# A hybrid decoder step on eight cores: the attention's products over the values a unit later, with output, scales and the last unit's rounding moved

## Chip, cores and metric

The kernel runs on all 8 cores of one Trainium2 chip (trn2). The metric is device time in microseconds of the slowest core; the profile is that of the slowest core, core 7. Names used below: PE is TensorE, DVE is VectorE, ACT is ScalarE, POOL is GpSimd, SP the queue that issues most DMAs.

## What is computed

One layer of a decoder over a prompt of 2048 tokens (width 1024) and 8 single sampled tokens. Three head groups share an input projection: a gated convolution, a causal attention with forget gates (8 heads of 64, "FoX"), and a cross attention on 256 memory tokens. Each group is normalised, one projection mixes them, and a SwiGLU follows. The part that the change touches is the prompt's FoX attention and the first mixing products behind it:

```python
def fox_prompt(q, k, v, logf):
    c = jnp.cumsum(logf, axis=1)
    ...
        s = jnp.einsum('bqhd,bkhd->bhqk', qi, k).astype(jnp.float32) * scale
        s = s + cqi[..., :, None] - ck[:, :, None, :]
        p = jax.nn.softmax(jnp.where(mask, s, -jnp.inf), axis=-1)
        return jnp.einsum('bhqk,bkhd->bqhd', p.astype(v.dtype), v)
...
def mix_out(y_conv, y_fox, y_mem, out_norm_g, w_out):
    y = jnp.concatenate([_normalize(y_conv), _normalize(y_fox), _normalize(y_mem)], axis=-1)
    y = (y * out_norm_g.astype(jnp.float32)).astype(y_conv.dtype)
    return y @ w_out
```

## The kernel before

Each core owns 16 of every 128 tokens, 256 queries and one sampled token, and computes the keys and values of all 2048 tokens itself. Operands of products are split in two: ACT copies the high half (rounded), DVE subtracts it from the full value for the low half, and a product is three matmuls (high by high, high by low, low by high).

The FoX attention runs over 12 units k = 0 to 11: four pairs of heads n = k // 3, three parts each (`pair_of`, `part_of`). Part 0 is the first 128 queries by the first 1024 keys, part 1 the second 128 queries by the same keys, part 2 the second 128 queries by the last 1024 keys. A unit has two heads, e = 0 and 1. Its steps, each handed on by semaphores between engines, are:

- `scores` (PE, L1786): products of queries and keys into four banks of PSUM, once the unit before has had its exponentials taken;
- `top_of` (DVE, L1303): a mask is added (parts 0 and 2) and the maximum taken over 1024 columns, one head after the other;
- `expose` (ACT, L799): the exponential with the row sum, into one of three weight buffers;
- `turn_weights` (PE, L1809): eight transposes by head, in two groups of four, into two PSUM banks in turn (`turn_bank`). A group waits until ACT and DVE have read the group two turns earlier;
- `weights_high` (ACT, L822) and `weights_low` (DVE, L1317): the two halves of the turned weights out of those banks into `turned_weights(e)`, a buffer of 256 columns by block, of which part 0 takes the first 128 and parts 1 and 2 the second 128;
- `weigh` (PE, L1868): 24 products of values and turned weights. Part 0 has none of its own: part 1's take all 256 columns for both, part 2's take 128;
- by pair: `keys_high`/`keys_low` and `values_high`/`values_low` split the next 1024 keys or values; `offsets` and `scales_of` (DVE) make the softmax's scales, `turn_scales` (PE) turns them to rows, `rows_of_scales` (ACT) copies these, and `pair_out` (DVE, L1365) writes the pair's output into `y`.

Each engine runs its own list, written by hand as a loop over the units, strictly in that order. On PE a unit is: `turn_weights(k, 0)`, `weigh(k - 1, 1)`, in a part 0 `turn_scales` of the pair before, `scores(k + 1)`, `turn_weights(k, 1)`, `weigh(k, 0)` (L1948 to L1970). On DVE it is `weights_low(k, 0)`, the extras of the unit, `top_of(k + 1, 0)` and `(k + 1, 1)`, `weights_low(k, 1)`, further extras (L1428 to L1473). On ACT it is `weights_high(k, 0)`, extras, `weights_high(k, 1)`, `expose(k + 1, 0)` and `(k + 1, 1)` (L918 to L961).

Some of the mixing is threaded through: y's tiles of the convolution and memory groups (EARLY) have their squares summed (unit 5), turned to rows of roots (after unit 7) and are normalised by DVE in unit 8 (`normed`); `early_high`/`early_low` and `late_high`/`late_low` split y's tiles into `y_hi`, `y_lo`, which lie at `EARLY_Y` and `LATE_Y`; `tile_high`/`tile_low` split tiles of w_out. `mix(0)` stands on PE in the last unit, `mix(1)` to `mix(7)` behind the loop, then the late tiles and the SwiGLU's products.

## Time and profile before

| | us |
|---|---|
| median of 3 runs (lowest to highest) | 666.89 (665.12 to 668.67) |
| the profiled execution, its time | 665.04 |
| its span, slowest core (7); the others 649.8 to 659.4 | 663.5 |
| busy in the span: PE / DVE / ACT / POOL | 589.8 / 423.5 / 295.2 / 97.6 |
| mean granted clock of PE, core 7 | 0.959 |

The clock is given as a share of the full 2.4 GHz; its other level is 1.2 GHz, so a stretch with 0.80 spent 40% of its time at the lower one. Busy time of PE counts overlapping products once. In a timeline the number in brackets is how long the engine was idle before the row, and who ended that.

### The profile page before, as it was taken

Reading aid. Unit: us, or ns where it says so; the run is one execution under the profiler, and the core shown is the slowest. Engines: PE = TensorE matmul, PEld = TensorE weight load, DVE = VectorE, ACT = ScalarE, POOL = GpSimd, SP = SyncE. Lnnn points to the kernel's source line nnn. Section 1 sums busy time; section 2 is a strip of 40 time slices with the busy share of each in tenths; the row PEclk is TensorE's granted clock in tenths of the full one; section 3 lists DMA queues with packets and bytes.
Section 4 is the critical chain, followed back from the end, with each engine's and each line's share of the span. In section 5 each row is a group of like instructions: output and inputs, shape, how many; then the busy total and the mean of one; then the engine's idle time right before and its main releaser. Section 6 shows DMA issues by size and latency. Waiting matters only on the chain.

```text
span 663.5 us, 13301 instructions; the slowest of 8 cores (649.8 to 663.5 us)
## 1 busy us (share of the span) xinstructions
PE 589.8 (89%) x4765; PEld 566.0 (85%) x4765; DVE 423.5 (64%) x775; ACT 295.2 (44%) x534; POOL 97.6 (15%) x108
## 2 busy tenths in 40 slices
PE   3898999977999999996878787898999999999994
PEld 3897997977899989885767676797999999999993
DVE  4787646363655856465767588886677667664552
ACT  5538443143131430255665468564454444444430
POOL 0102025344414354400000000000100000000000
PEclk9899899999899999999778689998999999999998
DMA  8999393736355443208000310262555555556601
GB/s 215 296 304 254 109 287 116 201 96 191 105 165 192 159 128 118 81 2 95 2 0 2 143 48 11 88 192 94 160 203 205 175 184 175 170 178 200 181 20 64
DMA packets 38802, 93.01 MB, mean 140 GB/s; under 512 B 13074, under 2 KB 19234, under 8 KB 37314
## 3 DMA queue, kind: packets, MB, share of 16 engines
q1 hardware_dynamic: 33922, 74.73, 37.9%
q0 software_dynamic: 4816, 17.43, 8.8%
q8 instruction: 39, 0.64, 0.4%
q14 instruction: 25, 0.20, 0.1%
HBM read 89.51 MB, written 2.65 MB: 139 GB/s over the span
## 4 chain that ended last, share of the span: by engine, by line
PE 54%; DVE 17%; issue 11%; DMA 9%; ACT 4%; POOL 4%; DVEq 1%; POOLq 0%; SPq 0%; ACTq 0%
PE ps L1600 14%; PE ps L1601 14%; PE ps L1602 14%; DMA on_chip_plain<-cache_k,on_chip_page_at 4%; DVE on_chip_split L1036 4%; PE ps L1802 3%; DMA on_chip_plain<-cache_v,on_chip_page_at 2%; PE ps L1816 2%; PE ps L1883 2%; POOL on_chip_plain L573 2%; DVE on_chip_split L1325 2%; DVE on_chip_split L1043 2%; ACT on_chip_split L835 1%; DMA on_chip_plain<-x_keys 1%; DVE on_chip_plain L1151 1%
## 5 line engine op out<-in xcount | busy, mean ns | idle before, releaser
L1600 PE MATMUL ps<-on_chip_split 128*128 128x258 f32 (+3 forms) x1232 | 356.0, 289 | 35.6 <-DVE on_chip_split L1043 19.2
L1601 PE MATMUL ps<-on_chip_split 128*128 128x258 f32 (+3 forms) x1232 | 352.3, 286 | 0.0
L1602 PE MATMUL ps<-on_chip_split 128*128 128x258 f32 (+3 forms) x1232 | 351.8, 286 | 0.0
L1600 PEld LDWEIGHTS ps<-on_chip_split 128*128 128x128 f32 x1232 | 236.7, 192 | 39.7 <-issue 39.3
L1601 PEld LDWEIGHTS ps<-on_chip_split 128*128 128x128 f32 x1232 | 237.2, 193 | 0.0
L1602 PEld LDWEIGHTS ps<-on_chip_split 128*128 128x128 f32 x1232 | 236.5, 192 | 0.0
L1043 DVE TENSOR_TENSOR on_chip_split<-on_chip_plain,on_chip_split 128x1024 fp32r<-128x1024 f32 (+1 forms) x92 | 109.9, 1201 | 60.0 <-ACT on_chip_split L689 59.5
L689 ACT ACTIVATE on_chip_split<-on_chip_plain 128x1024 fp32r<-128x1024 f32 (+1 forms) x92 | 93.6, 1033 | 38.4 <-PE ps L1602 35.8
L541 POOL TENSOR_TENSOR on_chip_roots<-on_chip_roots,on_chip_minus_half 128x2 f32<-128x2 f32 (+2 forms) x14 | 13.2, 942 | 417.9 <-DVE on_chip_roots L1550 213.5
L573 POOL TENSOR_TENSOR on_chip_plain<-on_chip_plain 128x512 f32<-128x512 f32 x34 | 42.7, 1257 | 30.9 <-ACT on_chip_sample_top L769 11.5
L1816 PE MATMUL ps<-on_chip_ident,on_chip_plain 128*128 128x128 f32 x192 | 29.3, 297 | 17.3 <-DVE on_chip_split L1325 15.7
L1816 PEld LDWEIGHTS ps<-on_chip_ident,on_chip_plain 128*128 128x128 f32 x192 | 22.5, 151 | 24.2 <-issue 24.2
L670 ACT ACTIVATE on_chip_plain<-ps 128x256 f32<-128x256 f32 (+1 forms) x10 | 3.9, 385 | 82.5 <-PE ps L1632 82.5
L1311 DVE TENSOR_REDUCE on_chip_plain<-ps 128x1 f32<-128x1024 f32 x24 | 29.0, 1223 | 14.3 <-PE ps L1806 12.6
L1036 DVE SCALAR_TENSOR_TENSOR on_chip_split<-on_chip_plain,on_chip_gains,on_chip_split 128x256 fp32r<-128x256 f32 x72 | 36.5, 577 | 1.9 <-ACT on_chip_split L661 1.9
L1883 PE MATMUL ps<-on_chip_split 128*66 128x160 f32 (+15 forms) x384 | 37.3, 257 | 0.0
L1883 PEld LDWEIGHTS ps<-on_chip_split 128*66 128x66 f32 x384 | 35.9, 156 | 0.0
L1151 DVE TENSOR_REDUCE on_chip_plain<-on_chip_plain 128x16 f32<-128x1024 f32 x16 | 19.5, 1220 | 24.2 <-POOL on_chip_plain L573 23.5
L661 ACT ACTIVATE on_chip_split<-on_chip_plain,on_chip_gains 128x256 fp32r<-128x256 f32 x72 | 29.7, 498 | 6.2 <-DMA on_chip_plain<-x_keys 6.2
L835 ACT ACTIVATE on_chip_split<-ps 128x512 fp32r<-128x512 f32 (+1 forms) x48 | 23.4, 524 | 19.0 <-PE ps L1816 15.9
L993 ACT ACTIVATE on_chip_split<-on_chip_plain 128x258 fp32r<-128x258 f32 x22 | 9.3, 421 | 50.6 <-DVE on_chip_plain L1574 50.6
L1325 DVE TENSOR_TENSOR on_chip_split<-ps,on_chip_split 128x512 fp32r<-128x512 f32 (+1 forms) x48 | 26.7, 595 | 7.6 <-ACT on_chip_split L835 7.3
(247 smaller groups left out, 562.1 us busy)
## 6 DMA issues: line engine op xcount, KB each, us to landing
on_chip_plain<-w_ff SPq DMA_DIRECT2D x44, 512.0 KB, 4.4
on_chip_plain<-w_own SPq DMA_DIRECT2D x16, 512.0 KB, 8.6
on_chip_plain<-x_keys SPq DMA_DIRECT2D x8, 1024.0 KB, 7.0
on_chip_plain<-key_rows SPq DMA_DIRECT2D x16, 512.0 KB, 9.3
on_chip_plain<-w_down SPq DMA_DIRECT2D x16, 512.0 KB, 3.7
on_chip_plain<-w_out SPq DMA_DIRECT2D x8, 512.0 KB, 4.9
on_chip_plain<-w_down SPq DMA_DIRECT2D x8, 384.0 KB, 3.5
on_chip_plain<-w_v SPq DMA_DIRECT2D x1, 2048.0 KB, 13.3
```

Of the source, the lines that this page charges most:

```text
L573: pool.tensor_tensor(to, to, by, ALU.mult).then_inc(s.item_made, 1)
L661: done = act.activation(h_of(r)[0][:, k, :], x_of(r)[:, k, :], ACT.Copy, scale=gain_of(r, k))
L689: act.activation(ring_hi(i)[:, 0:k, :], raw[i % RAW][:, 0:k, :], ACT.Copy).then_inc(s.t_hi, 1)
L835: act.activation(turned_weights(e)[0][:, 4 * g:4 * g + 4, at:P * (part > 0) + P], ps[:, turn_bank(u), :].rearrange("p (b c) -> p b c", b=4 ...
L1036: done = dve.scalar_tensor_tensor(out=lo[:, k, :], in0=x_of(r)[:, k, :], scalar=gain_of(r, k), in1=hi[:, k, :].bitcast(F32), op0=ALU.mult, ...
L1043: dve.tensor_tensor(ring_lo(i)[:, 0:k, :], raw[i % RAW][:, 0:k, :], ring_hi(i)[:, 0:k, :].bitcast(F32), ALU.subtract).then_inc(s.t_lo, 1)
L1325: dve.tensor_tensor(to, ps[:, turn_bank(u), :].rearrange("p (b c) -> p b c", b=4)[:, :, skip:], hi.bitcast(F32), ALU.subtract).then_inc(s. ...
L1600: pe.matmul(out, w_hi, x_hi, start=first and k == 0, stop=False)
L1601: pe.matmul(out, w_hi, x_lo, start=False, stop=False)
L1602: mm = pe.matmul(out, w_lo, x_hi, start=False, stop=last and k == n - 1)
L1816: mm = pe.transpose(ps[:, bank, P * b:P * (b + 1)], weights[a % 3][:, P * (4 * g + b):P * (4 * g + b + 1)], ident[:])
L1883: mm = pe.matmul(ps[0:VM, PV + e, to], vs[:, j, mine], ws[:, j, at:2 * P], start=part == 1 and turns == 0, stop=part == 2 and turns == 3 * ...
```

## The change

On PE, `scores(k + 1)` follows `turn_weights(k, 0)` at once; the scales of the pair before are turned behind it, and the products over the values come after `turn_weights(k, 1)` and are those of the unit before. Part 2's e = 1 products of a pair come two units late, in the part 1 of the next pair. To keep part 2's weights apart for so long, they move for the first three pairs out of `turned_weights` into the places where `y_hi` and `y_lo` come to lie later (`weights_at`); the waits of `weights_high` and the start of `early_high` are altered accordingly. On DVE, `pair_out` moves from ahead of the maxima to behind `weights_low(k, 1)` of the same unit, and part 2's values likewise. On ACT, part 2's values are rounded a unit later, squares move behind the exponentials, and `early_high` and `late_high` move to the end of the loop. In the last unit both engines split the values, the rest of the early tiles, two late tiles and a second tile of w_out ahead of that unit's turned weights; `mix(0)` moves behind the loop. Lines that are left out are marked.

```diff
+        def weights_at(k, e):
+            if part_of(k) == 2 and pair_of(k) < FH // 2 - 1:
+                at = (EARLY_Y, LATE_Y)[e]
+                return halves(at, HALF_BLOCKS, P), halves(at + HALF_BLOCKS * P, HALF_BLOCKS, P)
+            some = slice(P * (part_of(k) > 0), P * (part_of(k) > 0) + P)
+            return tuple(v[:, :, some] for v in turned_weights(e))
...
@@ ScalarE, weights_high @@
                         act.wait_ge(s.weighed, weighed_at(n - 1, 0, e) if n else MEM_ITEMS)
-                    elif part == 1 and n:
+                    elif part == 2 and n == FH // 2 - 1:
+                        act.wait_ge(s.weighed, weighed_at(n, 0, e))
+                    elif part == 2 and n:
                         act.wait_ge(s.weighed, weighed_at(n - 1, 1, e))
-                    elif part == 2:
-                        act.wait_ge(s.weighed, weighed_at(n, 0, e))
...
-                        act.activation(turned_weights(e)[0][:, 4 * g:4 * g + 4, at:P * (part > 0) + P],
+                        act.activation(weights_at(k, e)[0][:, 4 * g:4 * g + 4, skip:],
...
@@ ScalarE, late_high @@
-                    mixed_square(k)
...
@@ ScalarE, the loop over units @@
+                    if k == UNITS - 1:
+                        values_high(n, 1)
                     weights_high(k, 0)
...
                     if part == 1:
                         if n + 1 < FH // 2:
                             keys_high(n + 1, 0)
-                        values_high(n, 1)
                     if part == 2:
                         act.wait_ge(s.offset, n + 1)
                         act.activation(offset[:, n % 2, 2:4, :], offset[:, n % 2, 0:2, :], ACT.Exp).then_inc(s.offset_exp, 1)
                         if n + 1 < FH // 2:
+                            values_high(n, 1)
                             keys_high(n + 1, 1)
...
-                    if part == 2 and n:
+                    if k == UNITS - 1:
                         act.wait_ge(s.y_head, 1 + n)
-                        act.wait_ge(s.y_sum, 1)
+                        mixed_square(LATE[n - 1])
+                    if k == UNITS - 1:
                         late_high(LATE[n - 1])
-                    if k == EARLY_ROWS_AT + 2:
+                    if k == UNITS - 2:
+                        act.wait_ge(s.weighed, weighed_at(n - 1, 1, 1))
                         early_high(EARLY[:2])
-                    if k == EARLY_ROWS_AT + 3:
-                        early_high(EARLY[2:])
-                    if k >= UNITS - 2:
-                        tile_high(EARLY_T + k - UNITS + 2)
+                        tile_high(EARLY_T)
                     weights_high(k, 1)
                     if k + 1 < UNITS:
                         expose(k + 1, 0)
                         expose(k + 1, 1)
+                    if part == 2 and 0 < n < FH // 2 - 1:
+                        act.wait_ge(s.y_head, 1 + n)
+                        act.wait_ge(s.y_sum, 1)
+                        mixed_square(LATE[n - 1])
+                    if k == UNITS - 2:
+                        early_high(EARLY[2:])
+                        late_high(LATE[0])
+                        late_high(LATE[1])
+                        tile_high(EARLY_T + 1)
...
@@ VectorE, the loop over units @@
+                    if k == UNITS - 1:
+                        early_low(EARLY[2:])
+                        late_low(LATE[0])
+                        late_low(LATE[1])
+                        values_low(n, 1)
+                        tile_low(EARLY_T + 1)
                     weights_low(k, 0)
                     if part == 0 and n:
                         keys_low(n, 1)
                     if part == 2:
-                        values_low(n, 1)
-                    if k == 1:
-                        pair_out_mem()
-                    elif part == 1:
-                        pair_out(n - 1)
-                    if part == 2:
                         offsets(n)
...
-                    if k == UNITS - 1:
-                        early_low(EARLY[2:])
...
-                    if part == 0 and n >= 2:
-                        late_low(LATE[n - 2])
...
                     if part == 1 and n + 1 < FH // 2:
                         keys_low(n + 1, 0)
+                    if k == 1:
+                        pair_out_mem()
+                    elif part == 1:
+                        pair_out(n - 1)
...
                     if part == 2:
                         scales_of(n)
+                        if k + 1 < UNITS:
+                            values_low(n, 1)
                     if k == UNITS - 2:
                         early_low(EARLY[:2])
-                    if k >= UNITS - 2:
-                        tile_low(EARLY_T + k - UNITS + 2)
+                        tile_low(EARLY_T)
...
@@ TensorE, weigh @@
-                    hi, lo = turned_weights(e)
+                    hi, lo = turned_weights(e) if part == 1 else weights_at(k, e)
...
-                            at = RUN * j + P * (part == 2)
-                            to = slice(at + P * (part == 2), OWN + P * (part == 2))
-                            mm = pe.matmul(ps[0:VM, PV + e, to], vs[:, j, mine], ws[:, j, at:2 * P],
+                            to = slice(RUN * j + 2 * P * (part == 2), OWN + P * (part == 2))
+                            mm = pe.matmul(ps[0:VM, PV + e, to], vs[:, j, mine], ws[:, j, RUN * j:],
...
@@ TensorE, the loop over units @@
                     turn_weights(k, 0)
-                    if k:
-                        weigh(k - 1, 1)
                     if k == 0:
                         weigh_mem(1, 0)
                         weigh_mem(1, 1)
+                    if k + 1 < UNITS:
+                        scores(k + 1)
+                    else:
+                        weigh(k - 1, 0)
+                        weigh(k - 1, 1)
+                    if k == 0:
                         turn_scales_mem()
                     elif part_of(k) == 0:
                         turn_scales(pair_of(k) - 1)
-                    if k + 1 < UNITS:
-                        scores(k + 1)
                     turn_weights(k, 1)
-                    if k == UNITS - 1:
-                        mix(0)
-                    weigh(k, 0)
+                    if k and k + 1 < UNITS:
+                        weigh(k - 1, 0)
+                        if part_of(k) or pair_of(k) == FH // 2 - 1:
+                            weigh(k - 1, 1)
+                    if part_of(k) == 1 and 0 < pair_of(k) < FH // 2 - 1:
+                        weigh(k - 2, 1)
...
+                mix(0)
+                weigh(UNITS - 1, 0)
                 mix(1)
                 weigh(UNITS - 1, 1)
```

## Rows read from the trace of the kernel before

**Rows 1.** The page's first line, slowest core.
```profile
span 663.5 us, 13301 instructions; the slowest of 8 cores (649.8 to 663.5 us)
```

**Rows 2.** Busy time of each engine by stretch; columns stand in the first line.
```profile
core 7: us, PE busy (x) PEld busy (x) DVE busy (x) ACT busy (x) POOL busy (x), PEclk, DMA share, GB/s
304.70:334.85 30.15, 23.46 (x188) 19.47 (x188) 20.25 (x30) 19.15 (x35) 0.00 (x0) 0.89 0.31 43
334.85:366.30 31.45, 25.21 (x198) 21.82 (x198) 22.52 (x43) 18.53 (x33) 0.00 (x0) 0.84 0.01 1
366.30:401.66 35.36, 29.01 (x216) 25.33 (x216) 24.14 (x48) 19.41 (x35) 1.36 (x1) 0.81 0.24 90
401.66:418.94 17.28, 14.15 (x118) 11.77 (x118) 14.88 (x31) 13.84 (x25) 0.00 (x0) 0.90 0.20 63
418.94:432.36 13.42, 10.79 (x119) 10.44 (x119) 10.97 (x25) 5.97 (x13) 0.00 (x0) 1.00 0.18 43
432.36:663.50 231.14, 216.97 (x1782) 215.43 (x1779) 146.40 (x232) 101.39 (x148) 3.44 (x3) 0.98 0.50 158
```

**Rows 3.** Timeline of DVE, units 8 to 11: start, us, line, form, [idle before].
```profile
398.58 0.30 DVE L1310 TENSOR_TENSOR ps<-ps,on_chip_plain 128x128 f32<-128x128 f32 x1 [0.67 <-PE ps L1806]
...
401.66 1.01 DVE L1325 TENSOR_TENSOR on_chip_split<-ps,on_chip_split 128x512 fp32r<-128x512 f32 x2
402.59 0.15 DVE L1348 TENSOR_TENSOR on_chip_plain<-on_chip_plain 128x4 f32<-128x4 f32 x1
...
404.88 1.22 DVE L1296 TENSOR_TENSOR on_chip_split<-on_chip_plain,on_chip_split 128x1024 fp32r<-128x1024 f32 x1
406.01 0.48 DVE L1383 SCALAR_TENSOR_TENSOR on_chip_split<-on_chip_plain,on_chip_gains,on_chip_split 128x258 fp32r<-128x258 f32 x1
...
407.82 2.36 DVE L1311 TENSOR_REDUCE on_chip_plain<-ps 128x1 f32<-128x1024 f32 x2 [0.99 <-PE ps L1806]
410.10 1.01 DVE L1325 TENSOR_TENSOR on_chip_split<-ps,on_chip_split 128x512 fp32r<-128x512 f32 x2
...
413.56 0.41 DVE L1370 TENSOR_TENSOR on_chip_plain<-ps,on_chip_plain 64x256 f32<-64x256 f32 x1
...
415.86 0.30 DVE L1310 TENSOR_TENSOR ps<-ps,on_chip_plain 128x128 f32<-128x128 f32 x1 [0.26 <-DVE on_chip_plain L1372]
...
420.13 0.87 DVE L1383 SCALAR_TENSOR_TENSOR on_chip_split<-on_chip_plain,on_chip_gains,on_chip_split 128x258 fp32r<-128x258 f32 x2
420.92 1.22 DVE L1043 TENSOR_TENSOR on_chip_split<-on_chip_plain,on_chip_split 128x1024 fp32r<-128x1024 f32 x1
```

**Rows 4.** Timeline of PE, units 9 to 11: start, us, line, form, [idle before].
```profile
402.49 1.06 PE L1816 MATMUL ps<-on_chip_ident,on_chip_plain 128*128 128x128 f32 x8 [1.60 <-DVE on_chip_split L1325]
403.31 1.64 PE L1883 MATMUL ps<-on_chip_split 128*66 128x128 f32 x24
404.80 0.87 PE L1850 MATMUL ps<-on_chip_ident,on_chip_plain 128*128 128x128 f32 x6
405.60 0.96 PE L1802 MATMUL ps<-on_chip_split 64*128 64x512 f32 x6
...
410.92 1.23 PE L1816 MATMUL ps<-on_chip_ident,on_chip_plain 128*128 128x128 f32 x8 [2.19 <-DVE on_chip_split L1325]
...
420.74 2.47 PE L1883 MATMUL ps<-on_chip_split 128*66 128x256 f32 x24
```

**Rows 5.** Timeline of ACT in unit 9: an exponential and a copy.
```profile
400.41 1.11 ACT L807 ACTIVATE on_chip_plain<-ps,on_chip_plain 128x1024 f32<-128x1024 f32 x1 [0.38 <-DVE on_chip_plain L1311]
...
406.25 1.05 ACT L873 ACTIVATE on_chip_split<-on_chip_plain 128x1024 fp32r<-128x1024 f32 x1
```

**Rows 6.** Busy time by stretch around one fall of the clock; columns as above.
```profile
333.50:336.50 3.00, 1.40 (x18) 1.34 (x18) 2.67 (x7) 2.51 (x5) 0.00 (x0) 1.00 0.00 0
336.50:343.50 7.00, 7.00 (x47) 6.09 (x47) 3.06 (x7) 2.69 (x5) 0.00 (x0) 0.51 0.00 0
343.50:347.00 3.50, 1.58 (x14) 0.98 (x10) 2.83 (x3) 2.26 (x5) 0.00 (x0) 1.00 0.00 0
```

More of the change, by code:

```diff
@@ L833, in weights_high @@
                         skip = HD * g if part != 1 else 0
-                        at = P * (part > 0) + skip
-                        act.activation(turned_weights(e)[0][:, 4 * g:4 * g + 4, at:P * (part > 0) + P],
+                        act.activation(weights_at(k, e)[0][:, 4 * g:4 * g + 4, skip:],
                                        ps[:, turn_bank(u), :].rearrange("p (b c) -> p b c", b=4)[:, :, skip:], ACT.Copy).then_inc(s.turn_act, 1)
@@ L965, in _ @@
                 mixed_square(LATE[3])
-                act.activation(y_hi[LATE[3]], y[:, LATE[3], :], ACT.Copy, scale=gains[:, 2, LATE[3]:LATE[3] + 1]).then_inc(s.y_hi, 1)
+                late_high(LATE[3])
                 tile_high(EARLY_T + 3)
@@ L1322, in weights_low @@
                         skip = HD * g if part != 1 else 0
-                        at = P * (part > 0) + skip
-                        to, hi = (v[:, 4 * g:4 * g + 4, at:P * (part > 0) + P] for v in reversed(turned_weights(e)))
+                        to, hi = (v[:, 4 * g:4 * g + 4, skip:] for v in reversed(weights_at(k, e)))
                         dve.tensor_tensor(to, ps[:, turn_bank(u), :].rearrange("p (b c) -> p b c", b=4)[:, :, skip:], hi.bitcast(F32), ALU.subtract).then_inc(s.turn_dve, 1)
```

## Prediction

> **What bounds the kernel now.** I read the views from the outside in. The span first [rows 1]: the profiled execution took 665.04 us, its slowest core's span is 663.5, so 1.5 lie around it; it stands 1.85 below the median of 666.89. Then busy time by stretch [rows 2]. The change touches only the attention over the prompt, 304.70 to 432.36. After it TensorE is busy 217 of 231 us with the DMA engines at 0.50: a stage bound by products, which a head start passes through unchanged. In the attention nothing is full: from 366.30 to 401.66 PE is busy 29 of 35.4 us, and that at a granted clock of 0.81, DVE 24, ACT 19. So it is a loop of waits.
>
> The loop is read in DVE's and PE's order of time. A mark L_k is the start of DVE's second subtraction of unit k (L1325, e = 1). The edges of [rows 2] are L2 (334.85), L5, L8, L10 and 432.36, the start of mix(2). From L8 [rows 3, 4]: subtraction 401.66, 0.83 later PE turns unit 9 (402.49), then products of unit 8 (403.31, 1.49), turned scales (0.80), scores 405.60, DVE's maxima 407.82, next subtraction 410.10: 8.44 us, one link ending the wait of the next. DVE waited 0.99 for the scores, PE waited 1.60 and 2.19 for DVE. The 2.29 us of products and scales stand between turn and scores, though scores needs neither. One unit on, DVE did the pair's output (413.56 to 415.86, 2.30) before maxima whose scores were in.
>
> **The change part by part.** Terms: two subtractions 0.93 each; keys' or values' low half 1.13 (404.88 to 406.01); maxima 3.08 with masks (398.58 to 401.66), 2.28 without (part 1's); output 2.30 [rows 3]; the scale arithmetic 1.0 (402.59, over before 403.9), and 0.6 for the similar but shorter offsets; turn 0.82 to 1.0, scores 2.2 to DVE's start, products 2.4 (256 columns) or 1.5 (128) [rows 4]; one exponential 1.2 with its sum read, one copy 0.95 to 1.05 [rows 5].
>
> Scores ahead of the products. The bare loop is 0.83 + 1.0 + 2.2 + 3.08 = 7.1 us, or 6.3 into a part 1. Products (per pair 2 x 2.4 + 2 x 1.5), scales and the second turn move under DVE's maxima. That cover then runs out: DVE becomes the longest in two of three units.
>
> Unit of a part 0 (k = 3, 6, 9): DVE 0.93 + scale arithmetic 1.0 + values 1.13 + 0.93 + keys 1.13 + maxima 2.28 = 7.4. ACT binds a little later: scores end about 4.8 after the mark, scales 5.6, two copies of scale rows and values' high half to 7.3, two weight copies to 8.15, exponential to 9.3; the next turn, due at 8.6, starts near 9.3. Unit 3 also adds two sums of squares (0.8), unit 9 one (0.4). I take 8.35 and 7.8. Unit 6 starts with the turned sums of squares: DVE waits for PE's products of unit 4 (2 x 2.4, to about 10.9 after L4) and 1.3 more, so 9.9.
>
> Unit of a part 1 (4, 7, 10): the loop, with scores held by the second exponential that ACT ends late: 7.85, 7.9, 8.1. The output left this unit.
>
> Unit of a part 2 (5, 8): DVE 0.93 + keys 1.13 + output 2.30 + 0.93 + offsets 0.6 + maxima 3.08 = 9.1 (values' low half left it). PE in it: 1.0 + 2.1 + 1.0 + 4.8 = 8.9 plus 0.8 of waiting: its products end 10.9 after the mark and the next turn starts 1.0 late, which part 0's DVE sum absorbs. Unit 8 adds the early groups' normalisation (1.4), now on DVE's bound: 10.5.
>
> By stretch against [rows 2]: units 3 to 5: 8.35 + 7.85 + 9.1 = 25.3 for 31.45 (-6.1). Units 6 to 8: 9.9 + 7.9 + 10.5 = 28.3 for 35.36 (-7.1). Units 9 and 10: 15.9 for 17.28 (-1.4). Units 0 to 2: scores(1) passes the turned memory scales, and DVE's values and memory output pass behind, but PE has no products to fill with and scores(2) still waits for the keys: 27.7 for 30.15 (-2.4).
>
> The last unit costs. After L10 DVE now does 0.93, output 2.30, two early rounds 0.8, a tile 1.14 (420.92, its 1.22 less the overlap with the next), two more rounds 0.8, two late 0.8, values 1.13, a tile 1.14 = 9.0 us before the first subtraction of unit 11. PE has the turn to 1.8 and both products of unit 10 to 6.6, then waits: the second turn needs the bank, 9.7. Then 1.0 + mix(0) 1.5 + product 1.5 + mix(1) 1.5 + product 1.5 + scales 0.7 = 17.4 to mix(2), for 13.42: +4.0. What DVE did early (tile, rounds) isn't needed earlier: after 432.36 the pair's output still waits for the scale rows.
>
> Edits at nothing. The divided third part: same columns and instructions, 128 in place of a 256 stride; bounded by ACT's and DVE's copies of such blocks, 0 to 0.1 each way on 12 copies, none on the bound of a unit. Its new wait (products of the pair before, e = 1) has ACT's weight copies, exponentials and then the turn behind it, but that product ends in the unit of part 1, over 3 us earlier; if that cover went, a unit would grow by the 1.5 product. ACT's values' copy (1.05) waits behind the offsets' exponential, whose cover is DVE's maxima. Moved squares (0.4 each) lie after the exponentials. SP's loads of w_out and POOL's root keep their semaphores, which come earlier.
>
> Sum: -2.4 - 6.1 - 7.1 - 1.4 + 4.0 = -13.0, all at the full clock. The clock is the term the trace can't fix. In [rows 2] the lost shares (0.11, 0.16, 0.19, 0.10) are 2 x 16.8 = 34 us at 1.2 instead of 2.4 GHz. In [rows 6] it fell after 3 us in which PE was busy 1.40, and stayed for 7.0; after 3.5 us with 1.58 it didn't fall. With scores moved, PE's gaps shrink from 1.6 to 2.2 us [rows 4] per unit to about 0.8 to 1.7, so falls should be rarer, not gone; the last unit has a gap of 3.1. Bounds: no fall (0, with some 2 us more from the first units), and the 34 us as now, of which half, 17, would lengthen PE's work, about 6 of it with no DVE slack beside it. I take 8 us at the low level, 4 lost: nearer the low end, since DVE's units have 1 to 1.5 us of slack. So -9: 665.04 - 9 = 656.0, or 657.9 from the median; forecast 657.
>
> The Trainium skill, "TensorE: Matmul & The Clock Gate", Part 1, holds that the throttled state is the default and activity lifts it. Fewer gaps would then mean no falls, and the sum would be -13 and the first units' 2. [Rows 6] agree only in part: two stretches of like activity ended differently.
>
> **The rivals.** (a) The clock holds: -13.0 - 2 = -15, 650 from the profiled run; for it the filled gaps, against it the 3.1 us gap and the thin part 0 and 1 units. It is what the page's rule above gives.
> (b) The products become the bound at 1.2 GHz: part 2's 4.8 us become 9.6, past the mark by 5.8 instead of 1.0, and part 0 can absorb some 2. Three pairs lose 3 each: -13 + 9 = -4, 661 to 663.
> (c) Slower: the last unit. Its place is DVE's queue ahead of unit 11's subtraction, its price 4.0, and 3 more if PE's clock falls in the 3.1 us gap, over mix(0) to the scales. It decides if the loop gains under 7: if ACT's order (exponentials behind scale rows and values) holds the units, so that only the output's move counts (0.9 in units 4, 7, 10: 2.6), the time is 665.0 - 2.6 + 7 = 669.4.
> (d) It doesn't reach the end: the stage after is held by weights, not by the attention. 0.50 of the DMA engines and 217 busy of 231 speak against it; 665.
>
> **How the numbers follow.** Forecast 0.50, (a) 0.20, (b) 0.18, (c) 0.08, (d) 0.04. About 0.5% (3.3 us) is what a measurement of this kernel can tell from no change. Faster takes the forecast, (a) and over half of (b): 0.80; same the rest of (b) and (d): 0.12; slower (c): 0.08. The range leaves out (c) and the far end of (a): 649 to 665; the forecast's own range is 653 to 661.
>
> **What would show it.** L2 to L10 near 69 us instead of 84.1; DVE's idle before maxima gone in parts 0 and 2; products (L1883) after the second turn; scores starting 1 us after the first turn; L10 to mix(2) near 17 us with PE waiting some 3 us for DVE before unit 11's second turn; PEclk above 0.9 in each stretch; the stage from mix(2) to the end unchanged at 231. Wrong would make it: PEclk at 0.8 with products as the releaser of DVE's maxima; exponentials of ACT (L807's line) as the releaser of the turn in every unit; or a new wait of ACT's weight copies on products in the middle of the loop.

## The result, and the profile after

The changed kernel takes 658.12 us, median of 4 runs from 657.04 to 658.20; the kernel before, run beside it, has 666.00. The ratio is 0.9856 with a 95% interval of 0.9811 to 0.9900, and on two later chips 0.9825 (0.9751 to 0.9899) and 0.9839 (0.9810 to 0.9867). (The ratio compares undisturbed executions alone and need not be the quotient of the two medians.) The forecast was 657 with a range of 649 to 665: faster, as forecast, by 7 to 13 us of some 666 (the interval of the ratio). The profiled execution of after took 658.2 us where before's took 665.04, so 6.8 us are to be found between the two traces.

The page's first line and the busy times of the engines, against [rows 1]:

```profile
span 656.7 us, 13293 instructions; the slowest of 8 cores (648.6 to 656.7 us)
...
PE 584.3 (89%) x4765; PEld 560.8 (85%) x4765; DVE 423.7 (65%) x775; ACT 292.9 (45%) x534; POOL 97.8 (15%) x108
```

No engine has less to do: PE 584.3 for 589.8, DVE 423.7 for 423.5, ACT 292.9 for 295.2. What was gained is waiting, and time that the kernel before spent at the low clock. The same six stretches as in [rows 2], by the same marks, on the slowest core, which is core 7 again:

```profile
core 7: us, PE busy (x) PEld busy (x) DVE busy (x) ACT busy (x) POOL busy (x), PEclk, DMA share, GB/s
307.57:335.70 28.13, 21.53 (x141) 17.22 (x142) 19.29 (x30) 17.74 (x34) 0.00 (x0) 0.82 0.33 46
335.70:361.50 25.80, 22.49 (x207) 19.51 (x206) 22.45 (x43) 16.98 (x32) 0.00 (x0) 0.93 0.01 2
361.50:389.88 28.38, 24.68 (x224) 21.16 (x223) 23.36 (x48) 19.51 (x36) 1.36 (x1) 0.94 0.35 112
389.88:405.45 15.57, 12.86 (x132) 11.01 (x129) 13.66 (x24) 12.16 (x23) 0.00 (x0) 1.00 0.23 69
405.45:422.88 17.43, 14.55 (x142) 13.93 (x143) 14.49 (x35) 8.19 (x16) 0.00 (x0) 0.90 0.20 63
422.88:656.70 233.82, 218.22 (x1782) 216.67 (x1780) 145.40 (x229) 101.47 (x148) 3.44 (x3) 0.97 0.51 154
```

From the first turn to mix(2) the time fell from 127.66 to 115.31, by 12.35 us. Two things took 5.55 of it back: the attention began 2.87 us later (307.57 for 304.70), in code that the change doesn't touch, and the stage behind it took 233.82 for 231.14. In units 3 to 5 DVE is now busy 22.45 of 25.80 us, where it was 22.52 of 31.45.

How the loop runs now, in the timelines of PE and then DVE from the mark L8, against [rows 4] and [rows 3] (columns as there):

```profile
390.89 1.04 PE L1834 MATMUL ps<-on_chip_ident,on_chip_plain 128*128 128x128 f32 x8
391.86 0.98 PE L1820 MATMUL ps<-on_chip_split 64*128 64x512 f32 x6
...
393.93 0.87 PE L1868 MATMUL ps<-on_chip_ident,on_chip_plain 128*128 128x128 f32 x6
395.35 1.06 PE L1834 MATMUL ps<-on_chip_ident,on_chip_plain 128*128 128x128 f32 x8 [0.56 <-ACT on_chip_plain L859]
396.17 3.03 PE L1900 MATMUL ps<-on_chip_split 128*66 128x128 f32 x47
```

```profile
389.88 1.01 DVE L1342 TENSOR_TENSOR on_chip_split<-ps,on_chip_split 128x512 fp32r<-128x512 f32 x2
...
393.82 1.22 DVE L1314 TENSOR_TENSOR on_chip_split<-on_chip_plain,on_chip_split 128x1024 fp32r<-128x1024 f32 x1
394.95 0.42 DVE L1468 TENSOR_TENSOR on_chip_plain<-on_chip_plain 128x258 f32<-128x258 f32 x1
395.29 2.35 DVE L1329 TENSOR_REDUCE on_chip_plain<-ps 128x1 f32<-128x1024 f32 x2
397.56 1.01 DVE L1342 TENSOR_TENSOR on_chip_split<-ps,on_chip_split 128x512 fp32r<-128x512 f32 x2
```

Scores start 0.97 us after the first turn where it was 3.1, the products stand behind the second turn, and DVE goes from keys and sums into the maxima without the wait for scores that [rows 3] had at 407.82. The unit takes 7.68 us for 8.44, on this core without time at the low clock in either kernel.

The last unit pays, as DVE's and PE's timelines from L10 show:

```profile
405.45 1.28 DVE L1342 TENSOR_TENSOR on_chip_split<-ps,on_chip_split 128x512 fp32r<-128x512 f32 x2
...
410.90 1.68 DVE L1400 SCALAR_TENSOR_TENSOR on_chip_split<-on_chip_plain,on_chip_gains,on_chip_split 128x258 fp32r<-128x258 f32 x4
412.49 1.22 DVE L1319 TENSOR_TENSOR on_chip_split<-on_chip_plain,on_chip_split 128x1024 fp32r<-128x1024 f32 x1
413.63 1.22 DVE L1061 TENSOR_TENSOR on_chip_split<-on_chip_plain,on_chip_split 128x1024 fp32r<-128x1024 f32 x1
414.76 1.01 DVE L1342 TENSOR_TENSOR on_chip_split<-ps,on_chip_split 128x512 fp32r<-128x512 f32 x2
```

```profile
406.28 1.36 PE L1834 MATMUL ps<-on_chip_ident,on_chip_plain 128*128 128x128 f32 x8 [2.99 <-DVE on_chip_split L1342]
407.79 5.91 PE L1900 MATMUL ps<-on_chip_split 128*66 128x256 f32 x48 [0.15 <-DVE on_chip_plain L1389]
415.59 1.06 PE L1834 MATMUL ps<-on_chip_ident,on_chip_plain 128*128 128x128 f32 x8 [1.89 <-DVE on_chip_split L1342]
```

DVE reaches unit 11's first subtraction 9.3 us after L10, and PE's second turn waits for it. The 48 products before it took 5.91 us, not 4.8: PE had stood still for 2.99 us, and part of them ran at the low level. That ate PE's wait for DVE (1.89 in place of the 3.1 forecast) and cost nothing more: on all cores of three profiles of after, L10 to L11 is 12.5 us, with 3.4 to 6.7 us at the low level in it.

One slowest core isn't the whole picture, so the marks were read on all eight cores. On the mean of the cores the attention (first turn to the last turned scales) took 123.3 us before and 114.1 after, 9.2 less and not 12.35, because before's core 7 was its own slowest: L2 to L10 is 84.1 there and 78.4 to 82.8 on the other seven (mean of all 80.4), after 69.6 to 70.2 on all. The time to the first turn is 300.25 us on the mean of the cores before, and 304.4, 300.3 and 300.3 in three profiles of after. The late start belonged to the one execution.

### The profile page after: what moved, and what is told of

It reads as the page before. It is cut to its first block, busy times and chain, and to the rows that moved or that the text cites. A ratio compares the mean times of both kernels' runs of the same rounds, so it can differ in the third digit from the quotient of the medians.

```text
span 656.7 us, 13293 instructions; the slowest of 8 cores (648.6 to 656.7 us)
## 1 busy us (share of the span) xinstructions
PE 584.3 (89%) x4765; PEld 560.8 (85%) x4765; DVE 423.7 (65%) x775; ACT 292.9 (45%) x534; POOL 97.8 (15%) x108
## 3 DMA queue, kind: packets, MB, share of 16 engines
q0 software_dynamic: 4816, 17.43, 9.2%
HBM read 89.51 MB, written 2.65 MB: 140 GB/s over the span
## 4 chain that ended last, share of the span: by engine, by line
PE 52%; DVE 15%; DMA 12%; issue 9%; POOL 5%; ACT 4%; DVEq 1%; SPq 0%; POOLq 0%; ACTq 0%
PE ps L1618 13%; PE ps L1619 13%; PE ps L1620 13%; DMA on_chip_plain<-cache_k,on_chip_page_at 5%; DVE on_chip_split L1054 4%; PE ps L1900 3%; POOL on_chip_plain L583 3%; PE ps L1820 3%; DMA out_conv<-on_chip_plain 3%; PE ps L1834 2%; DMA on_chip_plain<-cache_v,on_chip_page_at 2%; POOL on_chip_plain L564 2%; DVE on_chip_plain L1169 2%; DMA on_chip_plain<-w_own 1%; DMA on_chip_plain<-x_keys 1%
## 5 line engine op out<-in xcount | busy, mean ns | idle before, releaser
L1618 PE MATMUL ps<-on_chip_split 128*128 128x258 f32 (+3 forms) x1232 | 356.4, 289 | 35.7 <-DVE on_chip_split L1061 20.3
L1061 DVE TENSOR_TENSOR on_chip_split<-on_chip_plain,on_chip_split 128x1024 fp32r<-128x1024 f32 (+1 forms) x92 | 109.9, 1200 | 61.4 <-ACT on_chip_split L699 60.9
L1900 PE MATMUL ps<-on_chip_split 128*66 128x160 f32 (+15 forms) x384 | 32.7, 244 | 0.2 <-DVE on_chip_plain L1389 0.2
L1900 PEld LDWEIGHTS ps<-on_chip_split 128*66 128x66 f32 x384 | 31.9, 143 | 0.5 <-issue 0.5
L844 ACT ACTIVATE on_chip_split<-ps 128x512 fp32r<-128x512 f32 (+1 forms) x48 | 23.0, 520 | 13.4 <-PE ps L1834 10.5
```

The source lines that it names most:

```text
L1061: dve.tensor_tensor(ring_lo(i)[:, 0:k, :], raw[i % RAW][:, 0:k, :], ring_hi(i)[:, 0:k, :].bitcast(F32), ALU.subtract).then_inc(s.t_lo, 1)
L1618: pe.matmul(out, w_hi, x_hi, start=first and k == 0, stop=False)
L1900: mm = pe.matmul(ps[0:VM, PV + e, to], vs[:, j, mine], ws[:, j, RUN * j:], start=part == 1 and turns == 0, stop=part == 2 and turns == 3 * ...
```

## The experiments

All readings are from profiled executions, means of the eight cores, in us; "stage after" is from the last turned scales to the end. A fall is a stretch in which PE's clock stood at 1.2 GHz; "with 3.4 us" means so long at that level. The ratio is to the kernel before on the same chip, with its 95% interval.

| kernel | ratio (interval) | attention | L2 to L10 | L10 to L11 | stage after |
|---|---|---|---|---|---|
| before | 1 | 123.3 | 80.4 | 8.5 | 232.6 |
| after | 0.9856 (0.9811 to 0.9900) | 114.1 | 69.8 | 12.5 | 234.3 |
| after_again | 0.9825 (0.9751 to 0.9899) | 114.8 | 69.8 | 12.5 | 234.8 |
| after_third | 0.9839 (0.9810 to 0.9867) | 114.7 | 70.1 | 12.5 | 234.5 |
| e1_scores_first | 0.9938 (0.9901 to 0.9974) | 122.2 | 80.2 | 8.5 | 234.8 |
| e6_scales_ahead | 0.9846 (0.9779 to 0.9913) | 114.5 | 74.8 | 8.5 | 233.5 |
| e3_one_unit_late | 0.9813 (0.9729 to 0.9897) | 116.8 | 72.0 | 12.5 | 233.4 |
| e4_output_back | 0.9855 (0.9749 to 0.9962) | 120.1 | 77.4 | 10.5 | 232.2 |
| e2_last_unit_dve | 0.9778 (0.9687 to 0.9868) | 112.6 | 69.8 | 10.1 | 232.8 |
| e2_again | 0.9812 (0.9779 to 0.9845) | 112.6 | 69.9 | 10.2 | 232.7 |
| e5_fill_gap | 0.9790 (0.9704 to 0.9876) | 112.3 | 69.4 | 10.2 | 233.2 |
| e8_variance_later | 0.9791 (0.9754 to 0.9828) | 112.3 | 69.7 | 10.2 | 233.1 |

The intervals are 0.6 to 2% wide and overlap, so the verdicts below go by the marks, which agree within a few tenths from core to core.

**One part alone: only the scores moved.** The kernel before, with this on PE:

```diff
                     turn_weights(k, 0)
-                    if k:
-                        weigh(k - 1, 1)
...
+                    if k + 1 < UNITS:
+                        scores(k + 1)
+                    if k:
+                        weigh(k - 1, 1)
+                    if k == 0:
                         turn_scales_mem()
                     elif part_of(k) == 0:
                         turn_scales(pair_of(k) - 1)
-                    if k + 1 < UNITS:
-                        scores(k + 1)
```

> The kernel before with one edit on PE: scores of the next unit stand straight behind the first turn, ahead of the products and the turned scales; nothing else of the change. Theory (the gain is the link taken out of the loop): L2 to L10 falls from 84.1 us to about 71 (units 3 to 10: 8.4, 8.7, 9.0, 8.8, 8.7, 10.4, 8.0, 8.7), and as the last unit stays as it was (13.4 from L10 to mix(2)), the time is 12 to 15 us below the kernel before, some 3 to 5 below the changed one: 652 to 655. Rival (the products' lateness is what pays, as products between scores and the second turn hold that turn and DVE's second subtraction): L2 to L10 stays above 78 us and the time is 660 or more.

The rival held in its numbers: L2 to L10 is 80.2 for 80.4 (77.3 to 82.0 by core), the attention 1.1 us shorter, the time 0.6% (ratio 0.9938). Scores ahead alone brings next to nothing. Where it went is seen in unit 9 on core 2, in PE's, ACT's and DVE's timelines:

```profile
390.40 1.60 PE L1883 MATMUL ps<-on_chip_split 128*66 128x128 f32 x24
391.86 0.87 PE L1850 MATMUL ps<-on_chip_ident,on_chip_plain 128*128 128x128 f32 x6
...
397.35 0.87 PE L1816 MATMUL ps<-on_chip_ident,on_chip_plain 128*128 128x128 f32 x3 [3.00 <-ACT on_chip_plain L807]
```

```profile
392.55 0.86 ACT L850 ACTIVATE on_chip_plain<-ps 64x384 f32<-64x384 f32 x2 [5.16 <-PE ps L1850]
393.31 1.05 ACT L873 ACTIVATE on_chip_split<-on_chip_plain 128x1024 fp32r<-128x1024 f32 x1
394.26 0.90 ACT L883 ACTIVATE on_chip_split<-on_chip_plain,on_chip_gains 128x258 fp32r<-128x258 f32 x2
395.06 0.85 ACT L835 ACTIVATE on_chip_split<-ps 128x512 fp32r<-128x512 f32 x2
```

```profile
395.74 1.02 DVE L1325 TENSOR_TENSOR on_chip_split<-ps,on_chip_split 128x512 fp32r<-128x512 f32 x2 [2.81 <-ACT on_chip_split L835]
```

ACT's list is strict: scale rows, values, early tiles, then the weight copies. It stood 5.16 us for the turned scales, which PE turns behind the products (1.46 us to the next start). DVE then waits 2.81 for ACT, and PE 3.00 for ACT's exponentials. The wait for scores has become a wait for scales. Not all of the 5.16 is order: here and on five more cores a fall of 3.4 us lies on the scores ahead (6 products in 1.5 us for 0.96). On cores 3 and 6, without one, ACT stands 3.60 and the unit takes 9.2 us; on the six it takes 10.75, and in the kernel before, without a fall on any core, 8.44. Behind L10, too, six cores have 6.8 us at the low level and need 15.9 us to the last turned scales where the other two need 12.8. The rival's own reason, products that hold the second turn, is what the next run tests.

**The scales moved too.** The last kernel with one more exchange:

```diff
-                    if k:
-                        weigh(k - 1, 1)
                     if k == 0:
                         turn_scales_mem()
                     elif part_of(k) == 0:
                         turn_scales(pair_of(k) - 1)
+                    if k:
+                        weigh(k - 1, 1)
```

> The kernel of the run e1_scores_first (before, with only the scores put right behind the first turn) in which the products of the unit before stand behind the turned scales too, not between scores and scales. Nothing is left out. Theory (in a part 0 the products between scores and turned scales delay ACT's scale rows, behind which its weight copies and so DVE's second subtraction wait): units 3, 6 and 9 (marks L2 to L3, L5 to L6, L8 to L9) fall from 9.6, 10.6 and 10.3 us to 8.4, 9.5 and 9.0, L2 to L10 from 80.1 to 76 to 78, and the attention on the mean of the cores from 122.2 to 118 to 120. Rival (it is the products ahead of the second turn, wherever the scales stand, that delay DVE): these units stay within 0.4 us and L2 to L10 at 79.5 or more; then only the products' lateness frees them.

The theory held, and more than it asked for: units 3, 6 and 9 fell from 9.2, 10.7 and 10.4 to 8.3, 9.3 and 7.8, L2 to L10 from 80.2 to 74.8, the attention from 122.2 to 114.5. The products still stand ahead of the second turn, so they weren't what held DVE. On cores without a fall in either run the three units fell from 9.2, 10.1 and 9.2 to 8.3, 9.1 and 7.8; the rest of their gain, and 2.3 us behind L10, is falls that e1 had. Unit 9 on core 6, PE and DVE:

```profile
387.69 0.87 PE L1850 MATMUL ps<-on_chip_ident,on_chip_plain 128*128 128x128 f32 x6
388.31 1.64 PE L1883 MATMUL ps<-on_chip_split 128*66 128x128 f32 x24
389.81 1.09 PE L1816 MATMUL ps<-on_chip_ident,on_chip_plain 128*128 128x128 f32 x8
```

```profile
391.57 1.02 DVE L1325 TENSOR_TENSOR on_chip_split<-ps,on_chip_split 128x512 fp32r<-128x512 f32 x2 [0.34 <-ACT on_chip_split L835]
```

DVE's wait is 0.34. These two exchanges on PE give the attention of the whole change (114.5 for 114.1 to 114.8), and on the same chip its time: 0.9846 (0.9779 to 0.9913) beside 0.9825 (0.9751 to 0.9899). The rest of the change nets nothing: its late products and moved output take L2 to L10 from 74.8 to 69.8, its last unit gives back 12.5 - 8.5 = 4.0, and units 0 to 2 give back 0.6 to 1.0.

**The second unit of lateness.** After, with part 2's e = 1 products one unit late:

```diff
                         weigh(k - 1, 0)
-                        if part_of(k) or pair_of(k) == FH // 2 - 1:
-                            weigh(k - 1, 1)
-                    if part_of(k) == 1 and 0 < pair_of(k) < FH // 2 - 1:
-                        weigh(k - 2, 1)
+                        weigh(k - 1, 1)
```

> The changed kernel with the second unit of lateness undone: both heads' products of a unit come in the next one, also part 2's for the first three pairs, which before came half in the unit after that. Theory (PE has slack in part 0 units only up to 1 us): the turn into units 4 and 7 comes 0.5 us late, PE's gap in those units grows from 1.6 to 3 us, and the clock may fall there as it did in unit 10; units 4 and 7 grow by 0.5 to 1.5 each: 1 to 3 us slower than the changed kernel. Rival (that lateness is worth nothing): within 0.5 us of the changed kernel.

L2 to L10 is 72.0 for 69.8, with units 4, 7 and 10 each 0.3 to 0.5 longer, and the attention 116.8. The time (0.9813) doesn't show it; the start and the stage after vary by as much. So the second unit of lateness is worth about 2 us, by the marks alone: the low end of the theory.

**The output back.** The last kernel with `pair_out` ahead of the maxima again:

```diff
+                    if k == 1:
+                        pair_out_mem()
+                    elif part == 1:
+                        pair_out(n - 1)
                     if part == 2:
                         offsets(n)
...
-                    if k == 1:
-                        pair_out_mem()
-                    elif part == 1:
-                        pair_out(n - 1)
```

> e3_one_unit_late with the pair's output put back ahead of the maxima in each part 1 unit. Theory (DVE's sum of a pair is what counts, not where the output stands in it): units 4, 7 and 10 grow by about 1 us each (DVE 0.93 + 1.13 + 1.2 + 2.3 + 3.1 = 8.7), units 5, 8 shrink by 0.7 to 2 each (PE's 8.9 then bounds them), and the last unit loses 2.3 from DVE's queue: between 1 slower and 3 faster than e3. Rival (the output's move pays as it stood between scores and maxima): 2.3 per pair lost, 5 to 7 slower than e3.

Units 4, 7 and 10 grew by 1.7 each (8.1, 8.3 and 8.4 to 9.8, 10.0 and 10.1), unit 5 fell by 0.3, L10 to L11 by 2.0: L2 to L10 plus 5.4, the attention plus 3.3. That lies between the two expectations. In a part 1 DVE sets the unit, so the output's 2.3 us show nearly in full; the part 2 that takes it over, in e3, is only 0.1 to 0.3 longer by it.

**DVE's order in the last unit.** After, with only what the first products of mix(0) need ahead of unit 11's weights:

```diff
                         early_low(EARLY[2:])
-                        late_low(LATE[0])
-                        late_low(LATE[1])
-                        values_low(n, 1)
-                        tile_low(EARLY_T + 1)
                     weights_low(k, 0)
...
+                    if k == UNITS - 1:
+                        values_low(n, 1)
...
                         if k + 1 < UNITS:
                             values_low(n, 1)
+                        else:
+                            tile_low(EARLY_T + 1)
+                            late_low(LATE[0])
+                            late_low(LATE[1])
```

> The changed kernel with DVE's queue of the last unit turned round: the first subtraction of unit 11 stands behind the early rounds alone; the values' low half comes behind the offsets, the tile of w_out and the two late rounds behind the second subtraction. Theory: the first subtraction starts when ACT has copied (412.1 in the changed kernel's times instead of 414.8), the second turn then waits for PE's own products (413.75 instead of 415.6), so L10 to mix(2) falls from 17.4 to about 15.6 and the time by 1.8. Rival (the DVE queue is the whole price of the last unit): L10 to mix(2) falls to about 13.4 and the time by 4. Second rival (the time goes to whatever DVE then does late): no change.

> The kernel of the run e2_last_unit_dve a second time, on the same chip as the changed kernel and the run before this one. If the turned order of DVE in the last unit is worth what the marks showed (L10 to L11 10.1 us for 12.5), the attention on the mean of the cores is again 112 to 113, some 2 us under the changed kernel's, and its time 1 to 3 us under the changed kernel's of this call; if the first measurement's 4 us came from the chip, the difference is under 1.

DVE and PE on core 7 of the first of the two:

```profile
411.35 1.02 DVE L1342 TENSOR_TENSOR on_chip_split<-ps,on_chip_split 128x512 fp32r<-128x512 f32 x2 [0.78 <-ACT on_chip_split L844]
```

```profile
406.59 6.13 PE L1902 MATMUL ps<-on_chip_split 128*66 128x256 f32 x48 [0.28 <-DVE on_chip_plain L1389]
412.56 1.04 PE L1836 MATMUL ps<-on_chip_ident,on_chip_plain 128*128 128x128 f32 x8
```

The first subtraction stands 7.1 us after L10 (404.26) where it was 9.3, and PE's second turn follows the products without a wait. L10 to mix(2) is 15.6 us on this core for 17.43, L10 to L11 10.1 and 10.2 on the mean for 12.5, the attention 112.6 both times: the theory held. On one chip this kernel takes 651.35 us and after 654.42, 3.1 less. On the mean of the cores the attention is 2.1 shorter (112.6 for 114.7), and the stage after 1.8 (232.7 for 234.5), which is a matter of the clock, as the last runs show. The two sets of runs hardly meet (649.39 to 653.92 and 653.81 to 656.27): on this chip this order beats both kernels.

**The gap ahead of the last products filled.** That kernel, with unit 8's e = 1 products moved into unit 10, where PE waits 2.99, and with some of ACT's rounding moved behind the exponentials and the last copies (lines added there are left out):

```diff
-                        if part_of(k) or pair_of(k) == FH // 2 - 1:
+                        if part_of(k):
                             weigh(k - 1, 1)
-                    if part_of(k) == 1 and 0 < pair_of(k) < FH // 2 - 1:
+                    if part_of(k) == 1 and pair_of(k):
                         weigh(k - 2, 1)
...
-                    if k == UNITS - 2:
-                        act.wait_ge(s.weighed, weighed_at(n - 1, 1, 1))
-                        early_high(EARLY[:2])
-                        tile_high(EARLY_T)
```

> The kernel of the run e2_last_unit_dve with the products of part 2's e = 1 of the second pair (unit 8) moved from PE's last unit into unit 10, where PE waits 2.99 us, and with ACT's rounding of the first early tiles and of a tile of w_out put behind the exponentials and the last values behind the last weight copies. Nothing is left out. Theory (PE's gap ahead of the last unit's products is what puts them at the low clock): the products of unit 10 take 4.7 us where they took 6.1, L10 to mix(2) falls from 15.6 to about 14, the attention on the mean of the cores from 112.6 to 111 to 112, and the time stands 1 to 2 us under that run's. Rival (the gap is only a place for work that nobody waits for, and what ACT puts behind the exponentials comes back as its own queue ahead of the last unit's copies): the attention stays within 0.5 us of 112.6 and L10 to mix(2) at 15 to 16.

The rival held on the mean of the cores. PE on core 7, then on core 3:

```profile
397.21 1.23 PE L1835 MATMUL ps<-on_chip_ident,on_chip_plain 128*128 128x128 f32 x8 [1.60 <-DVE on_chip_split L1341]
398.71 6.14 PE L1901 MATMUL ps<-on_chip_split 128*66 128x256 f32 x48 [0.28 <-DVE on_chip_plain L1388]
```

```profile
405.16 4.62 PE L1901 MATMUL ps<-on_chip_split 128*66 128x256 f32 x48 [0.28 <-DVE on_chip_plain L1388]
```

The gap is 1.60 for 2.99, and the products still take 6.14 us on seven cores, with the clock at 0.50 in the middle of them on core 7. The attention is 112.3 for 112.6. Core 3 has the same gap of 1.60 and no fall: its products take 4.62, and the last turned scales come 13.9 us after L10 where the other cores have 15.0. So in this order, with DVE's queue shortened, a fall there costs 1.1 us, and the length of the gap alone doesn't decide whether it comes.

**Unit 6.** The e2 order, with the reading of the turned sums behind the scales and the values' low half:

```diff
-                    if k == EARLY_SUMS_AT:
-                        mixed_variance("early_sums", (0, 2))
                     if part == 2:
                         scales_of(n)
...
+                    if k == EARLY_SUMS_AT:
+                        mixed_variance("early_sums", (0, 2))
```

> The kernel of the run e2_last_unit_dve with one DVE step moved: the reading of the turned sums of squares (unit 5) goes behind the softmax's scale arithmetic and the values' low half, where it stood ahead of them. Nothing is left out. Theory (unit 6 is 10.0 us because DVE waits 2.07 us there for sums that PE turns behind 4.8 us of products): the 2.1 us of other work fill the wait, the wait is gone, unit 6 (L5 to L6) falls from 10.0 to 9.0 to 9.4, where ACT's scale rows and second exponential bind, the other units stay within 0.1, and the attention on the mean of the cores falls by 0.6 to 1.0 against e2. Rival (PE's late first turn of unit 6 binds in any case, 2.8 us after the mark L5): unit 6 stays at 9.7 to 10.0. The time would show neither: under 1 us of 654.

DVE on core 6, first of the e2 order and then of this kernel:

```profile
360.00 0.23 DVE L1419 TENSOR_SCALAR on_chip_roots<-ps 128x3 f32<-128x3 f32 x2 [2.07 <-PE ps L1918]
...
362.60 1.02 DVE L1342 TENSOR_TENSOR on_chip_split<-ps,on_chip_split 128x512 fp32r<-128x512 f32 x2
```

```profile
357.74 0.23 DVE L1419 TENSOR_SCALAR on_chip_roots<-ps 128x3 f32<-128x3 f32 x2
358.92 1.02 DVE L1342 TENSOR_TENSOR on_chip_split<-ps,on_chip_split 128x512 fp32r<-128x512 f32 x2 [0.96 <-ACT on_chip_split L844]
```

The wait of 2.07 is gone, and 0.96 of it comes back as a wait for ACT's copy of what PE turned late. Unit 6 is 9.67 on the mean (9.6 on six cores, 10.0 on two) for 10.0 and 10.1, unit 7 0.16 longer, the attention 112.3 for 112.6, the time 651.37 beside 651.35. Half of the theory and half of the rival: both the sums and PE's late turn hold that unit.

**The changed kernel twice more**, for the spread and as a measure on the other chips.

> The changed kernel as it is, a second time, on the chip and beside the runs of the kernel before that the other kernels of this call have. The attention from the first turn to the last turned scales should take 114 us on the mean of the cores within 1, and L2 to L10 69.7 within 0.5 on every core. If the late start of its first profile (304.4 us on the mean of the cores to the first turn, 299 to 301 in the other kernels) was a matter of that execution, the start is now 298 to 302 and the ratio to the kernel before 0.980 to 0.986; if it is the change's (the squares and roundings that moved lie behind the first turn, so nothing of it should reach that far back), the start is again over 303.

> The changed kernel as it is, a third time, as the measure for the two other runs of this call. The attention on the mean of the cores 114 to 115, L2 to L10 69.5 to 70.1, the ratio to the kernel before 0.981 to 0.987. Of the stage from the last turned scales to the end: in its two earlier runs 234.3 and 234.8 us on the mean of the cores where the kernel before had 232.6; if that comes with the changed kernel it is over 234 again and the low clock behind PE's gap near 420 us lasts about 7 us on most cores, and in the two runs of the e2 order, if theirs was that order's, it lasts 3.4 and the stage is 232.5 to 233.5.

The start is back at 300.3 both times, and the attention and L2 to L10 are as expected. The stage after stays long, 234.8 and 234.5, where the kernel before and the e2 order have 232.6 to 232.8. It goes with falls of the clock; in after_third 6.8 us or more came on four of the eight cores, not on most. From 17 to 20 us behind the last turned scales PE stands twice, 0.84 and 1.81 us on after's core 7, for DVE's halves of w_out's tiles (L1061). The windows behind it, from after on core 7 and from after_third on core 0 (stretch, length, PE busy, PEclk, DMA share, GB/s):

```profile
440.26:442.26 2.00, 0.19 (x2) 0.78 0.83 221
442.26:444.26 2.00, 2.00 (x10) 0.50 0.72 215
444.26:446.26 2.00, 2.00 (x11) 0.50 0.57 219
446.26:448.26 2.00, 2.00 (x12) 0.51 0.00 0
```

```profile
433.91:435.91 2.00, 0.20 (x2) 1.00 0.83 223
435.91:437.91 2.00, 2.00 (x13) 0.63 0.66 184
437.91:439.91 2.00, 2.00 (x11) 0.52 0.32 129
439.91:441.91 2.00, 2.00 (x19) 1.00 0.00 0
```

A stretch of 2 us at a clock c spent 4 x (1 - c) us at the low level: 6.8 us above, 3.4 below. In the kernel before and both runs of the e2 order every one of the 24 cores has one fall of 3.4 us in the first 58 us of that stage. In the three runs of after 7 of 24 do (stage after 233.0 on their mean), 14 have 6.8 us in one fall or two (234.6), and 3 more than that (238.2). The price is 1.6 us for 3.4 us at the low level. But the longer time there isn't bound to after's order. e1 and e6, which keep the last unit of the kernel before, have 6.8 us on 6 and 5 of their cores, e3 on 5, and e4, whose last unit is after's but for the output, on none. Over the 64 cores of these four runs, of the kernel before and of after, it goes with the moment of the first fall: where that starts 18.9 to 20.0 us behind the last turned scales, 6.8 us or more follow (33 cores); where it starts at 20.3 to 21.2, only 3.4 (30 cores; one has none). The same gap of PE stands in all of them. What sets that moment stays open, so the 1.8 us that the e2 order gains in this stage can't be put down to the order either.

## Why the prediction came out

Step by step on the profiled core, in the prediction's own terms:

| step | predicted | measured |
|---|---|---|
| units 0 to 2 | 27.7 | 28.13 |
| units 3, 4, 5 | 8.35, 7.85, 9.1 | 8.53, 7.65, 9.62 |
| units 6, 7, 8 | 9.9, 7.9, 10.5 | 10.01, 7.74, 10.63 |
| units 9, 10 | 7.8, 8.1 | 7.68, 7.89 |
| L2 to L10 | 69.5 | 69.75 |
| L10 to mix(2) | 17.4 | 17.43 |
| sum at full clock | -13.0 | -12.35 |
| clock, in the attention | +4 | +0.65 by the sum, held in the line above |
| stage after | 0 | +2.68 |
| start | 0 | +2.87, of that execution |
| in all, profiled executions | -9 | -6.8 |

**Right: the units' lengths.** From unit 3 on each is within 0.2 us but unit 5 (0.5), and the first stretch within 0.4. (The terms given for a part 2 add up to 8.97, not 9.1; what unit 5 has beyond them is mostly DVE's, which stands 0.62 us behind the output.) The runs bear the reasons out: DVE binds a part 2 and, with the output in it, a part 1 (e4); ACT's scale rows bind a part 0 (e1, e6); the sums behind PE's products hold unit 6 (e8). The last unit's +4.0 was right in size and place, and e2 turned half of it back by DVE's order alone.

**Wrong: the step that priced the clock.** It took 8 us at the low level and put half on the attention's path. By the windows of after, units 0 to 2 have 2 x 0.18 x 28.13 = 10.1 us at the low level and L2 to mix(2) 2 x (0.07 x 25.80 + 0.06 x 28.38 + 0.10 x 17.43) = 10.5, yet the whole took 115.31 us where the full-clock sum had 127.66 - 13.0 = 114.66. So PE spent over twice the 8 us at the low level, and by that sum it cost 0.65 us, not 4. In the part 2 units the slow products lie under DVE's work: in three profiles of after, unit 5 takes 9.6 us and unit 8 10.6 on every core, on the 8 of 48 readings without a fall and on the 40 with 3.4 us. Where PE sets the pace a fall does cost: unit 3 of the kernel before took 8.4 us without one, 10.0 with 3.4 us, 11.5 with 6.8 and 12.9 with 10.2. The Trainium skill, "TensorE: Matmul & The Clock Gate", Terms, prices throttled time at the share of pulses lost, half at this level. In that unit (1.5 us for 3.4) and in the stage after, where PE is full (1.6 for 3.4), the traces agree; in units 5 and 8 of after they don't.

**Wrong: "the stage from mix(2) to the end unchanged at 231".** From the last turned scales on it is 1.7 to 2.2 us longer on the mean of the cores in all three runs of after. The prediction asked only whether a head start passes through that stage, which it does, and not what the clock does in it. It had put the low clock's price on the wrong stage.

**Mis-sized: what core 7 stands for, and what the -13.0 holds.** The 14.6 us between 84.1 and 69.5 were this core's; the mean of the cores gained 80.4 - 69.8 = 10.6, since the falls of the clock in the kernel before hit core 7 more than others. And the sum sets units at the full clock against times of before with its falls in them, so it isn't what the shorter loop alone brings. Of the 6.1 us in units 3 to 5, 4.7 were such falls on core 7: unit 3 took 11.59 there and 8.43 to 8.46 on the four cores without a fall, unit 5 11.03 and 9.50 on the other seven. After, these two take 8.1 to 8.7 and 9.62: at the full clock they gained nothing. Units 4, 7 and 9, which core 7 of before ran without a fall, gained 1.2, 1.1 and 0.8 us. In units 6, 8 and 10 of before every core has falls, so no row parts waits from clock there.

The number came out in part by luck. On core 7 the 4 us set down for the clock, hardly paid in the attention, stood in for the 2.68 behind it and the 2.87 of the start. On the mean of the cores it is -9.2 to -8.4 in the attention and about +2 behind it, and a smaller spread of the cores. On the chip of after_third the slowest core's span stands on average 663.12 - 657.16 = 6.0 us above the mean of the cores in the runs of the kernel before, and 653.14 - 648.33 = 4.8 in those of after.

**The rivals.** (a), the clock holds: no. The prediction looked for a clock above 0.9 in each stretch; the first is at 0.82 where before had 0.89 [rows 2], and 10.5 us at the low level are left behind it. The rule that activity lifts the throttled state (the Trainium skill, "TensorE: Matmul & The Clock Gate", Part 1) did not show in e5, where 24 products more in the gap left the fall as it was on seven of eight cores. (b), products bound at 1.2 GHz: no, unit 8 is 10.6 with DVE's sum in it, with a fall or without. (c), slower through the last unit: its price of 4.0 was there, its condition wasn't, as the loop gained 10.6; in e1, with the products left between scores and scales, ACT does hold the units, and the loop gains 0.3. (d): no, the medians fell by 7.9 to 10.5 us.

## What to carry to other kernels

Where several engines each run a fixed list, move the producer of every wait in the unit, not only of the one that shows: scores ahead of the products brought 1 us, scores and scales 9. Then price each further edit by its own marks: here the rest of the change netted nothing until DVE's queue in the last unit stood in the order in which its readers need it. And read the marks on all cores, with the clock beside each unit: the slowest core of one profile carried more falls than the rest, and part of what looked like a shorter loop was falls that no longer lay on the path.

## What the runs showed that was not expected

The same gap of PE, 2.65 us in two pieces behind the last turned scales, is followed by 3.4 us at the low level on some cores and by 6.8 on others, in the same execution, in one fall or with a second some 17 us further on; which of the two comes goes with when the first fall starts, within some tenths of a us. The time to the first turn of the attention, in code that no kernel here touches, was 298.8 to 304.4 us on the mean of the cores: as much as most of the edits are worth.
